# Second expert's narrow columns sent and multiplied behind the first's, and three gate and query weight items in three fp32r passes

## What was changed

In the projection, items 1, 2 and 3 are split by VectorE into a high part (into the arena, two buffers in turn) and a low part (in place), 1024 columns of SBUF at a time, and multiplied in three passes; the low part of the rows is made when item 0 has been multiplied. GpSimd's clearing of the three areas beneath the buffers comes later. In the expert stage the second expert's narrow columns are computed right behind the first's, ahead of the first's full columns. Five full parts of the first expert are sent ahead of the second's narrow parts, the rest behind them, and the rows of the next expert are picked after a phase (half of a part group) and not after both. A part waits for the last user of its own place, and for the landing of the part 23 before it, but no longer for that part's use.

```diff
+Q_PARTS = (("high", 1, 0), ("high", 1, 1), ("high", 1, 2), ("high", 1, 3), ("low", 1, 0), ("low", 1, 1), ("low", 1, 2), ("low", 1, 3),
+           "taken", ("high", 2, 0), ("high", 2, 1), ("rows", 0, 0), ("rows", 0, 1), ("high", 2, 2), ("high", 2, 3), ("low", 2, 0),
+           "taken", ("low", 2, 1), ("low", 2, 2), ("low", 2, 3), "taken", ("high", 3, 0), ("high", 3, 1), ("high", 3, 2), ("high", 3, 3),
+           ("low", 3, 0), ("low", 3, 1), "taken", ("low", 3, 2), ("low", 3, 3))
...
-    "0N 0F 1N 0D 1F 1D 2N 2F 2D 3N 3F 3D 4N 4F 4D 5N 6N 5F 5D 6F 7N 6D 7F 7D").split())
+    "0N 1N 0F 0D 1F 1D 2N 2F 2D 3N 3F 3D 4N 4F 4D 5N 6N 5F 5D 6F 7N 6D 7F 7D").split())
...
-TURN_ROWS = {(0, NARROW): 1, (1, NARROW): 2, (2, NARROW): 3, (3, NARROW): 4, (4, NARROW): 5, (4, FULL): 6, (5, FULL): 7}
-SIZES = tuple(4 * WIDE[0] // CHUNK if s < 16 else 4 for p, s in STREAM)
+TURN_ROWS = {(0, 0): 1, (0, 3): 2, (2, 1): 3, (3, 1): 4, (4, 1): 5, (4, 3): 6, (5, 3): 7}
+AHEAD = 5
+SENT = (*STREAM[:16], *STREAM[32:32 + AHEAD], *STREAM[16:32], *STREAM[32 + AHEAD:])
+SIZES = tuple(4 * WIDE[0] // CHUNK if s < 16 else 4 for p, s in SENT)
...
-SENT_FIRST = (*range(13), 20, 13, 14, 16, 22, 15, 17, 18, 19, 21)
+SENT_FIRST = (*range(13), 20, 13, 14, 16, 15, 17, 18, 19)
...
+            if n == 32 + AHEAD:
+                home, end = 0, 0
...
-            there = [m for m in range(max(0, n - 40), n) if places[m][0] == home and places[m][1] < last and first < places[m][2]]
-            return max(there + [n - RAWS]) if there or n >= RAWS else None
+            there = [m for m in range(max(0, n - 60), n) if places[m][0] == home and places[m][1] < last and first < places[m][2]]
+            return max(there, key=lambda m: STREAM.index(SENT[m])) if there else None
...
+        w_hi = [over(f"w_hi{n}", [P, ITEM], at_arena + 4 * at) for n, at in enumerate((12288, 8192))]
...
+        def q_quarter(i, q):
+
+            a = slice(QUART * q, QUART * q + QUART)
+            return ring[:, i, a], w_hi[(i + 1) % 2][:, a], ring_lo[i][:, a]
...
+                if n >= RAWS:
+                    sp.wait_ge(part_full[n % RAWS], 16 * (landed_before[n % RAWS] + n // RAWS))
...
-            pool.memset(a_st, 0.0).then_inc(zeroed, 1)
+            pool.wait_ge(proj_ready, 6)
             pool.memset(a_ql, 0.0)
             pool.memset(a_kl, 0.0).then_inc(zeroed, 1)
+            pool.wait_ge(proj_ready, 8)
+            pool.memset(a_st, 0.0).then_inc(zeroed, 1)
...
+            def part_made(kind, i, q):
+
+                if kind == "rows":
+                    dve.wait_ge(proj_ready, 2)
+                    dve.wait_ge(v_hi, 1)
+                    ks = slice(4 * q, 4 * q + 4)
+                    dve.tensor_tensor(f_xlo[:, ks, :], xT[:, ks, :], f_xhi[:, ks, :].bitcast(F32),
+                                      ALU.subtract).then_inc(parts_made, 1)
+                    return
+                whole, high, low = q_quarter(i, q)
+                if kind == "high":
+                    dve.wait_ge(slot_full[i], full(i))
+                    if i == 3:
+                        dve.wait_ge(proj_ready, 4)
+                    dve.tensor_copy(high, whole).then_inc(parts_made, 1)
+                else:
+                    dve.wait_ge(parts_made, Q_MADE.index(("high", i, q)) + 1)
+                    dve.tensor_tensor(low, whole, high.bitcast(F32), ALU.subtract).then_inc(parts_made, 1)
...
-            dve.wait_ge(proj_ready, 8)
-            dve.tensor_tensor(f_xlo[:, :, :], xT[:, :, :], f_xhi[:, :, :].bitcast(F32), ALU.subtract).then_inc(v_lo, 1)
...
+                    for kind in range(3):
+                        for k in range(KD):
+                            high, low = (part[:, 512 * (k % 2) + c0:512 * (k % 2) + c0 + P] for part in q_quarter(i, k // 2)[1:])
...
+                            last = mm(dst, low if kind == 1 else high, (f_xlo if kind == 2 else f_xhi)[:, k, :],
+                                      start=kind == 0 and k == 0, stop=kind == 2 and k == KD - 1)
...
-                wide(p, 2 * part)
...
-                wide(p, 2 * part + 1)
-                if (p, part) in TURN_ROWS:
-                    pick(TURN_ROWS[p, part])
+                for ph in (2 * part, 2 * part + 1):
+                    if (p, ph) == (LAST, 1):
+                        spread_turned()
+                    wide(p, ph)
+                    if (p, ph) in TURN_ROWS:
+                        pick(TURN_ROWS[p, ph])
```

More of the change, by code:

```diff
@@ L62 @@
 N_VG = 17
+Q_PARTS = (("high", 1, 0), ("high", 1, 1), ("high", 1, 2), ("high", 1, 3), ("low", 1, 0), ("low", 1, 1), ("low", 1, 2), ("low", 1, 3),
+           "taken", ("high", 2, 0), ("high", 2, 1), ("rows", 0, 0), ("rows", 0, 1), ("high", 2, 2), ("high", 2, 3), ("low", 2, 0),
+           "taken", ("low", 2, 1), ("low", 2, 2), ("low", 2, 3), "taken", ("high", 3, 0), ("high", 3, 1), ("high", 3, 2), ("high", 3, 3),
+           ("low", 3, 0), ("low", 3, 1), "taken", ("low", 3, 2), ("low", 3, 3))
+Q_MADE = tuple(part for part in Q_PARTS if part != "taken")
+N_QV = len(Q_MADE)
 N_PLACE = ((6, 0), (6, 2), (0, 0), (0, 2), (1, 0), (1, 2), (6, 0))
@@ L335, in trunk @@
         m_sl = A(4, 512)
+        m_ahead = A(DEEP[0], 32)
         assert A.at <= 4096
@@ L346, in trunk @@
         m_got = (m_xt[:, 0, :, :, :].rearrange("p g b t -> p (g b t)"), m_t[1][:, 2:4, :, :].rearrange("p g b t -> p (g b t)"))
-        assert sorted(SENT_FIRST) == list(range(RAWS)) and places[20] == (2, 0, 4) and places[21] == (2, 4, 8) and places[22][0] == 3
+        assert sorted(SENT_FIRST) == list(range(16 + AHEAD)) and places[20:24] == [(2, 0, 4), (2, 4, 7), (3, 0, 3), (0, 0, 3)]
         assert LAST % 2 and GROUPS[LAST] == 2 and DEEP[1] == 16
@@ L373, in trunk @@
         sg_ready, res_ps, oT_lo = sem("sg_ready"), sem("res_ps"), sem("oT_lo")
-        v_hi, v_lo = sem("v_hi"), sem("v_lo")
+        v_hi, parts_made = sem("v_hi"), sem("parts_made")
         gu_ps, sl_ready, hm_ready, hT_ps, hT_ready = (
@@ L540, in inner @@
             if (p, c) == (1, 0):
-                return m_t[g][:, 3, 0:DEEP[0], :]
+                return m_ahead if g else m_t[0][:, 3, :, :]
             if (p, c) == (5, 0):
@@ L554, in trunk @@
         for p, part in ORDER:
-            turns += [(p, ph, g) for ph in ((0, 1), (2, 3), (4,))[part] for g in range(GROUPS[p])]
-            if (p, part) == (LAST, NARROW):
-                turns.insert(turns.index((LAST, 1, 0)), (LAST, "P turned", 0))
-            if (p, part) in TURN_ROWS:
-                q = TURN_ROWS[p, part]
-                turns += [(q, "rows", r) for r in range(ROW_BANKS[q])]
+            for ph in ((0, 1), (2, 3), (4,))[part]:
+                if (p, ph) == (LAST, 1):
+                    turns.append((LAST, "P turned", 0))
+                turns += [(p, ph, g) for g in range(GROUPS[p])]
+                if (p, ph) in TURN_ROWS:
+                    q = TURN_ROWS[p, ph]
+                    turns += [(q, "rows", r) for r in range(ROW_BANKS[q])]
         def bank_of(*turn):
@@ L587, in part_used @@
         def part_used(n):
-            p, s = STREAM[n]
+            p, s = SENT[n]
             if s + 1 == N_PART:
@@ L593, in part_used @@
                 return e_ps, products(p, phase_of(s)[0]) + GROUPS[p]
-            return w_free, sum(not ends_phase(q) for _, q in STREAM[:n + 1])
+            return w_free, sum(not ends_phase(q) for _, q in STREAM[:STREAM.index((p, s)) + 1])
         PICKED = GROUPS[0] + LAST
@@ L1237, in _, with gate_taken @@
             dve.wait_ge(masks_ok, 6)
-            for j in range(4):
+            def gate_taken(j):
                 cc, xx, kk = (v[:, 2 * j:2 * j + 2, :] for v in (a_c, a_x, a_k))
@@ L1243, in _ @@
                 dve.tensor_tensor(kk, cc, bank[:, j, :], ALU.subtract).then_inc(f_taken, 1)
+            def part_made(kind, i, q):
[15 more added lines that the diff above has]
+                    dve.tensor_tensor(low, whole, high.bitcast(F32), ALU.subtract).then_inc(parts_made, 1)
+            gates = 0
+            for part in Q_PARTS:
+                if part == "taken":
+                    gate_taken(gates)
+                    gates += 1
+                else:
+                    part_made(*part)
             def weight_low(*ss):
@@ L1248, in weight_low @@
                     dve.tensor_tensor(v_quarter(s)[1], v_quarter(s)[0], v_quarter(s)[2].bitcast(F32),
-                                      ALU.subtract).then_inc(v_lo, 1)
+                                      ALU.subtract).then_inc(parts_made, 1)
             weight_low(0, 1, 2, 3, 4, 5, 6, 7)
-            dve.wait_ge(proj_ready, 8)
-            dve.tensor_tensor(f_xlo[:, :, :], xT[:, :, :], f_xhi[:, :, :].bitcast(F32), ALU.subtract).then_inc(v_lo, 1)
             weight_low(8, 9, 10, 11)
@@ L1879, in _ @@
                     continue
[L1880 to L1890, removed]
+                for ph in (2 * part, 2 * part + 1):
+                    for g in range(GROUPS[p] if ph % 2 else 0):
+                        at = inners(p, part) + g
```

(45 more changed lines are left out.)

## The computation

```python
def hgrn2_mixer(xn, w_in, w_out, g_norm, lb):
    q, f, i, g = jnp.split(xn @ w_in, 4, axis=-1)
    logf = jnp.logaddexp(jnp.log(lb), jnp.log1p(-lb) + jax.nn.log_sigmoid(f))
    key = (1.0 - lb) * jax.nn.sigmoid(-f)
    o = hgrn2_chunk_scan(heads(jax.nn.silu(q)), heads(key), heads(i), heads(logf))
    ...
    return (o * jax.nn.silu(g)) @ w_out

def moe_swiglu(xn, w_router, w_gu, w_down):
    vals, idx = lax.top_k(xn @ w_router, TOP_K)
    wts = jax.nn.softmax(vals, axis=-1)
    combine = jnp.sum(jax.nn.one_hot(idx, N_EXPERTS) * wts[..., None], axis=-2)
    for e in range(N_EXPERTS):
        out = out + combine[..., e:e + 1] * swiglu(xn, w_gu[e], w_down[e])
    return out
```

## The kernel as it stood

| what | value |
|---|---|
| median of 3 runs | 1409.35 us (1407.71 to 1411.45) |
| the profiled execution | 1409.92 us, span 1408.0 us |
| TensorE busy | 1353.7 us (96%) |
| VectorE, ScalarE busy | 435.4 us (31%), 290.5 us (21%) |
| weight queue (q1) | 428.90 MB, 77.6% of 16 engines' span |
| moved, slices of 35.2 us from 634 us on | 411 to 421 GB/s, the last slice 211 |
| mean recorded length of an fp32r weight load, 128x128 | 188 ns |
| VectorE subtraction, 128x1024 to fp32r | 1226 ns |
| TensorE waiting for in_moe weights, 480 to 1408 us | 13.1 + 3.9 + 0.6 + 0.2 us |

### Profiler output for the unedited kernel

The page is one execution under the profiler, slowest core; times in us unless marked ns, Lnnn a source line. Parts: engine busy times, 40 slices in busy tenths (PEclk is TensorE's granted clock), DMA queues, the critical chain, the costliest instruction groups (busy, mean ns, idle before and its releaser), DMA issues.

```text
span 1408.0 us, 30461 instructions
## 1 busy us (share of the span) xinstructions
PE 1353.7 (96%) x13679; PEld 776.8 (55%) x13679; DVE 435.4 (31%) x691; ACT 290.5 (21%) x537; POOL 54.9 (4%) x92
## 2 busy tenths in 40 slices
PE   7999899999999999999999999999999998999986
PEld 6888778888777654434544344345335433334533
DVE  1389855554665863402000110110120011011011
ACT  4654454443652541000000000000000000000000
POOL 3000100000011100000000000000000000000010
PEclk9999999999999999999999999999999999999999
DMA  9423395545700836899999999999999999999995
GB/s 362 173 71 112 126 328 190 184 156 162 197 11 1 327 115 247 315 339 411 419 420 417 419 420 416 420 420 416 420 421 415 417 420 421 420 418 418 419 419 211
DMA packets 109786, 436.98 MB, mean 310 GB/s; under 512 B 10597, under 2 KB 37262, under 8 KB 78930
## 3 DMA queue, kind: packets, MB, share of 16 engines
q1 hardware_dynamic: 104680, 428.90, 77.6%
q0 software_dynamic: 2016, 5.66, 1.0%
q10 hardware_dynamic: 2954, 0.40, 0.2%
HBM read 431.26 MB, written 3.68 MB: 309 GB/s over the span
## 4 chain that ended last, share of the span: by engine, by line
PE 84%; DMA 6%; DVE 6%; SPq 2%; POOL 1%; issue 1%; ACT 1%; DVEq 0%; ACTq 0%
PE bank L2502 35%; PE bank L2509 15%; PE bank L2096 9%; PE bank L2113 4%; PE bank L1966 4%; PE bank L2007 3%; DMA ring<-in_moe_w_down 2%; DMA arena<-in_moe_w_gu 2%; PE bank L2359 2%; PE bank L1988 2%; PE bank L2182 2%; DMA ring<-in_moe_w_gu 2%; PE bank L2483 2%; PE bank L2040 1%; SPq L666 1%
## 5 line engine op out<-in xcount | busy, mean ns | idle before, releaser
L2502 PE MATMUL bank<-ring,xT 128*32 128x384 f32 (+1 forms) x4744 | 448.8, 537 | 0.3 <-DMA ring<-in_moe_w_gu 0.2
L2502 PEld LDWEIGHTS bank<-ring,xT 128*32 128x32 f32 x4744 | 154.7, 110 | 286.9 <-issue 278.6
L2509 PE MATMUL bank<-ring,arena 128*32 128x256 f32 x3936 | 219.1, 380 | 13.3 <-DMA ring<-in_moe_w_down 13.1
L1870 DVE TENSOR_TENSOR arena<-arena,bank 128x384 f32<-128x384 f32 (+1 forms) x44 | 26.2, 595 | 636.3 <-PE bank L2502 636.3
L2509 PEld LDWEIGHTS bank<-ring,arena 128*32 128x32 f32 x3936 | 126.5, 110 | 105.5 <-DMA ring<-in_moe_w_down 23.7
L1173 ACT ACTIVATE arena<-bank 128x384 f32<-128x384 f32 (+1 forms) x44 | 23.9, 544 | 388.3 <-PE bank L2502 388.3
L1347 DVE TENSOR_TENSOR ring_lo<-ring,f_whi 128x1024 fp32r<-128x1024 f32 x66 | 80.6, 1226 | 74.4 <-ACT f_whi L959 74.4
L1179 ACT ACTIVATE arena<-bank 128x256 f32<-128x256 f32 x21 | 8.1, 385 | 410.3 <-PE bank L2509 409.7
L2502 PE MATMUL bank<-arena,xT 128*32 128x512 f32 (+1 forms) x888 | 88.5, 548 | 0.6 <-DMA arena<-in_moe_w_gu 0.6
L959 ACT ACTIVATE f_whi<-ring 128x1024 fp32r<-128x1024 f32 x66 | 69.8, 1062 | 78.4 <-PE bank L2096 48.1
L2502 PEld LDWEIGHTS bank<-arena,xT 128*32 128x32 f32 x888 | 29.0, 110 | 56.2 <-issue 54.6
(11 more groups left out here) (323 smaller groups left out, 1304.1 us busy)
## 6 DMA issues: line engine op xcount, KB each, us to landing
ring<-in_moe_w_gu SPq DMA_DIRECT2D x104, 1024.0 KB, 26.5
ring<-in_moe_w_down SPq DMA_DIRECT2D x90, 1024.0 KB, 26.9
ring<-in_moe_w_gu SPq DMA_DIRECT2D x111, 768.0 KB, 22.2
arena<-in_moe_w_gu SPq DMA_DIRECT2D x24, 1024.0 KB, 25.7
ring<-in_ffn_w_gu SPq DMA_DIRECT2D x22, 1024.0 KB, 8.1
arena<-in_moe_w_down SPq DMA_DIRECT2D x22, 1024.0 KB, 26.9
ring<-in_hgrn_w_in SPq DMA_DIRECT2D x16, 1024.0 KB, 15.5
arena<-in_moe_w_gu SPq DMA_DIRECT2D x17, 768.0 KB, 23.3
```

Of the source, the lines that this page charges most:

```text
L2502: last = mm(bank[32 * j:32 * j + 32, b, 0:WIDE[c]], m_xt[:, x, g, k, :], w[:, WIDE[c] * j:WIDE[c] * j + WIDE[c]], start=k == 0, stop=k == ...
L2509: last = mm(bank[32 * j:32 * j + 32, y, 0:256], x[:, b, :], w[:, b % 2, 256 * j:256 * j + 256], start=c == 0 and b == 0, stop=c == 1 and b ...
```

## On the chip

The edit saved 0.76% of the run time.

The changed kernel takes 1398.13 us (median of 5, 1395.96 to 1400.99) beside 1407.88 us of the kernel before in the same comparison; the ratio is 0.9924 with a 95% interval of 0.9911 to 0.9938, so 8.8 to 12.5 us are gone. The profiled execution has a span of 1396.3 us in place of 1408.0.

What follows compares the result with a forecast made beforehand. The prediction took TensorE to bound the projection stage and the weight stream the expert stage. Gains of 9 us (7 from passes, plus the 2.30 us subtraction) and 8 us gave 1392 us, range 1383 to 1402.

Steps and rivals of the forecast that it cites:

- both of its terms: Projection stage: 9 us gained; expert stage: 8 us gained from a weight stream that runs faster early on.
- Three passes in place of plain float32: Projection, items 1 to 3: 288 passes of an estimated 122 ns, about 35 us in place of 41.9, 7 us less.
- The feared price of 188 ns: Projection rival: each 256-column pass costs a weight load's recorded length; items take 54 us, total about 1414 us; slower 0.04.
- The low rows off the path: Projection: TensorE's 2.30 us wait for the subtraction that makes the rows' low part leaves the path.
- The added work on VectorE: Projection: VectorE gains about 26 us of subtractions and roundings, but is mostly idle in this stretch.
- The stream sets the end of the expert stage: Expert stage: the weight stream sets the time, with queues at 418 to 420 GB/s from about 640 us to the end.
- The stream's gain: Expert stage, 560 to 640 us: about 415 GB/s, 7.7 MB more, 18 us of stream, of which 8 us is taken.
- a guess, that places hold the stream for the first 31 us: Expert stage start: the first 31 us are held to what the first expert's three groups release; one reason for taking 8 us.

## Afterwards

### Why the prediction was right in direction and range, and too large in both of its terms

The main cause of the gain is the projection. With that part of the change alone the kernel took 1401.77 us beside 1409.43, 7.7 us less; with the expert part alone 1405.42 us, 4.0 us less. Both together took 1398.13 beside 1407.88 us. The intervals of the two parts overlap (4.1 to 8.7 and 2.7 to 5.8 us), but the traces put the same order on them: the last of the pair products that TensorE makes between the projection's passes comes 7.4 us earlier, and the expert stage is 2.9 us shorter. The prediction was 1392 us, from 9 us in the projection and 8 in the expert stage. Its range, 1383 to 1402, is wide enough to hold 1398; its middle was 6 us too low.

**Three passes in place of plain float32: right.** The prediction put one fp32r pass of 256 columns at 122 ns, half of a 512-column pass plus its overhead, and the three items at 35 us, 7 us less than before. They took 35.3 us, 122.6 ns for a pass, where plain float32 needed 41.9: 6.6 us less. The feared price of 188 ns, the recorded length of a weight load, did not come: loads are still recorded with 191 ns, yet a pass follows every 122 ns, so the recorded length of a load is not what a pass has to wait for. The Trainium skill ("TensorE: Matmul & The Clock Gate", "LDWEIGHTS (loading the stationary operand)") gives a load its column count over 1.2 in ns, by which 128 columns would take an estimated 107 ns. The trace agrees in that loads can follow each other faster than recorded: the plain 128-column products, each with a load, come every 112 ns (3.57 us for 32).

**The low rows off the path: mis-sized.** VectorE makes the low fp32r part of the rows by a subtraction. The prediction took its whole 2.3 us as time on the path, because the chain of waits showed it as a piece of its own. But TensorE's wait for it was only 0.5 us by the list of waits: meanwhile it made eight passes that need no low rows. In the kernel before, 16 passes were left behind that piece (3.92 us), in the changed one 24 (5.46 us), and the difference, 1.5 us, is work that the chain did not show. From the end of the plain products at 69.45 us to the end of these 24 passes at 75.74 us the kernel before took 6.3 us, the changed one takes 5.5: the low rows were worth 0.8 us, not 2.3. So the products of weight item 4 and later seem 8.9 us earlier, and the last pair products are 7.4 us earlier (131.68 against 139.07 us), near the 7.7 us that the projection part alone gave.

**The added work on VectorE cost next to nothing.** The prediction held VectorE to be mostly idle there. Twelve roundings of 686 ns and twelve subtractions of 1219 ns lie in the first 49 us. The list of waits has none of TensorE for their results, only 0.4 us for the low rows, which VectorE makes behind the first of them. The Trainium skill ("VectorE: DVE Perf Modes", "The perf-mode tier table") says that a float32 copy within SBUF runs at twice the rate of a two-tensor operation; the trace comes near to it, 686 against 1219 ns for the same 1024 columns, a factor of 1.8.

**The stream sets the end of the expert stage: right.** Its full rate, which the prediction gave as 418 to 420 GB/s, was 411 to 421 by slices of 35 us. With 4.2 MB of weights fewer to load and all products kept, the kernel took 1389.46 us, 8.7 us less than the changed one. With some 9 us of products left out instead, early in the stage, it took 1396.96 us, 1.2 us less, and the stage became 1.6 us shorter.

**The stream's gain: the step that failed.** The prediction reckoned with 415 GB/s over the 80 us in which the kernel before moved 250 to 378, 7.7 MB. As some parts had to wait, it counted only 8 us of that, about 3.4 MB. The stage became 2.9 us shorter. GB/s moved, by time from the first expert product:

| us from the first expert product | before | changed | two parts ahead of the routing | places freed sooner | both of the last two |
|---|---|---|---|---|---|
| -50 to 0, mean | 196 | 154 | 185 | 154 | 185 |
| 0 to 10 | 193 | 115 | 117 | 109 | 110 |
| 10 to 20 | 355 | 421 | 422 | 405 | 411 |
| 20 to 30 | 391 | 417 | 408 | 420 | 419 |
| 30 to 40 | 189 | 332 | 184 | 420 | 421 |
| 40 to 50 | 386 | 385 | 390 | 419 | 420 |
| 50 to 100, mean | 383 | 422 | 422 | 420 | 420 |

The changed kernel moves 3.5 MB more in the first 100 us (means of 378 against 343 GB/s), not 7.7 in 80, and 2.1 MB less before that, since two parts of the first expert are no longer sent ahead. Net 1.4 MB, about 3.4 us at 419 GB/s, beside 2.9 measured. The same sum, what has moved from 50 us before the first expert product to 100 us behind it, fits the other three runs within 0.6 us: beside the changed kernel it is 0.1, 0.9 and 2.6 MB more in the order of the table, or 0.1, 2.2 and 6.1 us, where the stages are 0.1, 1.6 and 5.6 us shorter. Over the 700 us behind that, all five move 419 GB/s.

The obvious culprit is the routing, which tells which expert comes second: two narrow parts (the first 384 of each 512 columns) of that expert now wait for it, and the queue waits 15.5 us there. It is not what held the time. With these two parts sent before the routing (their columns taken from the first expert's weights) the kernel took 1398.33 us, the same, and the 1.6 MB that were early were missing again 30 to 40 us later (184 GB/s in place of 332). The first expert's remaining full parts need places in memory that the second expert's narrow parts hold, and TensorE does not begin to leave those until it has finished the first expert's narrow columns, about 33 us into the stage (two phases of 15.5 us and a row pick of 1.7). Until then what has landed is set by the places, not by when the parts could be sent. Where TensorE left the first places sooner, by leaving out most of the third group's narrow products of the first expert, the dip went, and the same two early parts shortened the stage by 4.0 us (832.4 to 828.4 us, 1396.96 to 1394.50 by medians). This is the stretch that the prediction had dealt with by a guess, that places hold the stream for the first 31 us: they held it for 50.

What stays open: the expert part holds several changes (the order of products, the order of sending, earlier row picks, the dropped wait for a part's use), and which of them brought the 2.9 us was not tried. In the projection, what the passes and the low rows are worth is told apart by the trace alone.

### What to carry to other kernels

A piece of the chain of waits is not all idle time: look in the list of waits how long the engine stood, and count what it did behind the piece in both kernels, since work done meanwhile moves with it. Where a stream is fed into a limited number of places, sum what can have landed by a given moment (places filled and places left) before giving a faster stretch its full rate: bytes sent earlier are worth nothing while the next free place comes at the same moment. A stage's length, from one product to another, told parts of 3 us apart in single profiles, where whole executions scatter by as much.

### What the runs showed of the hardware that was not expected

Executions of the same code reached the expert stage 3.7 us apart. Part of it stands beside the mean granted clock of TensorE from 400 to 450 us, a stretch in which the engine has gaps (busy 46.94 of 50 us in three executions with the new projection): 0.97 in those that reached the first expert product at 551.9 and 552.8 us, 0.93 in the one at 555.6 us. With the old projection it was 0.97 in the execution that got there at 557.6 us and 0.93 in the one at 561.1 us. So a little of the stretch was spent at the lower of the clock's two levels (1.2 GHz) in each, and more in the later ones. That this is the cause was not tried.
